# A hybrid decoder layer on eight cores: sine table, sample tile and modulation rows in another order

## The edit

The first sine table (`table(0, ...)`) leaves its places between the last copies of `hT`: its first step comes behind them, its other three behind ScalarE's DMA issues of `U`. VectorE computes the sample tile's columns of `hT` (`sample`) between the products and the writes of the last LC group, through scratch in the buffer of the fourth table. Each modulation row from 1 on stands earlier in the order of bank 7, on TensorE, ScalarE and GpSimd; row 7 stands where row 6 stood. The load of row 2's weights no longer waits for the DMAs of U's second tile, and the first of the two `wGM` loads stands behind the load of row 6's weights and the work of row 4.

```diff
--- before.py
+++ after.py
@@ -84,7 +84,7 @@
 PROW_AT = PAIR_AT + 16384
 
 
-B7 = ["states", "row0", "row1", "past0", "row2", "fin0", "past1", "row3", "past2", "row4", "fin1", "past3", "row5", "row6", "fin2", "row7",
+B7 = ["states", "row0", "row1", "row2", "past0", "row3", "fin0", "past1", "row4", "past2", "row5", "fin1", "past3", "row6", "row7", "fin2",
       "fin3", "finp"]
 B7_AT = {name: n + 1 for n, name in enumerate(B7)}
 def stage_s5(nc, K):
@@ -145,7 +145,7 @@
     prow = at(nc, "fin_p_rows", [32, 128], F32, PROW_AT)
     wvt = at(nc, "wvt", [128, 2048], F32, PAIR_AT)
     wv = [wvt[:, i * 512:(i + 1) * 512].rearrange("p (s a b) -> p s a b", s=2, a=16) for i in range(4)]
-    smt = [wvt[:, i * 512:(i + 1) * 512].rearrange("p (k n j) -> p k n j", k=4, j=8) for i in range(2)]
+    smt = [EE[:, 3, 1, i * 512:(i + 1) * 512].rearrange("p (k n j) -> p k n j", k=4, j=8) for i in range(2)]
     mk = run(PAIR_AT + 8192)
     modT = mk("modT", [128, 16, 17]); bg1 = mk("bg1", [128, 24])
     acol = mk("acol", [128, 3, 16]); ang = mk("ang", [128, 2, 16])
@@ -348,7 +348,6 @@
                     e.wait_ge(s_b7, B7_AT["row0"])
                 elif j == 2:
                     e.wait_ge(s_b7, B7_AT["row1"])
-                    U_landed(e, 1)
                 elif j == 4:
                     e.wait_ge(s_sps, 4)
                 else:
@@ -397,22 +396,24 @@
             load_w(1)
             row(0)
             load_b(1)
-            for q in range(4):
+            for q in range(2):
                 K_windows(q)
+            load_w(2)
             row(1)
-            load_w(2)
             load_b(2)
+            for q in range(2, 4):
+                K_windows(q)
             load_w(3)
-            load_w(4)
             row(2)
             load_b(3)
+            load_w(4)
             load_w(5)
             row(3)
             load_b(4)
-            load_gm(1)
             load_w(6)
             row(4)
             load_b(5)
+            load_gm(1)
             load_w(7)
             row(5)
             load_b(6)
@@ -663,19 +664,20 @@
             proj(1, 1)
             la(0)
             proj(1, 2)
+            row(1)
             k_window(2)
             proj(1, 3)
             k_window(3)
             proj(1, 4)
-            row(1)
             la(1)
             proj(2, 0)
             proj(2, 1)
-            past(0)
             la(2)
             proj(2, 2)
             proj(2, 3)
             proj(2, 4)
+            row(2)
+            past(0)
             y(0, 0)
             y(0, 1)
             la(3)
@@ -683,7 +685,7 @@
             y(0, 2)
             proj(3, 1)
             y(0, 3)
-            row(2)
+            row(3)
             proj(3, 2)
             y(0, 4)
             la(4)
@@ -694,14 +696,14 @@
             fin_rows(0)
             y(0, 7)
             past(1)
-            row(3)
+            row(4)
             y(1, 0)
             y(1, 1)
             la(5)
             y(1, 2)
             past(2)
             y(1, 3)
-            row(4)
+            row(5)
             y(1, 4)
             y(1, 5)
             la(6)
@@ -709,17 +711,16 @@
             fin_rows(1)
             y(1, 7)
             past(3)
-            row(5)
+            row(6)
             y(2, 0)
             y(2, 1)
             la(7)
             y(2, 2)
             y(2, 3)
-            row(6)
+            row(7)
             for j in range(4, 8):
                 y(2, j)
             fin_rows(2)
-            row(7)
             for j in range(7):
                 y_inner(3, j)
             for j in range(7):
@@ -785,8 +786,6 @@
                         square(4 * (b + 1) + k - 1)
                     if b < 3 and k == 4:
                         root(b + 1, 4)
-                    if b == 3 and half:
-                        table(0, k - 4)
 
             def la(i):
                 hf, q = 1 - i // 4, i % 4
@@ -882,6 +881,7 @@
             root(4, 1)
             u_evict(0, 2)
             block_evict(3, 1)
+            table(0, 0)
             u_evict(0, 3)
             u_evict(0, 4)
             for hf in range(2):
@@ -889,26 +889,29 @@
                 e.wait_ge(s_lps, 8)
                 e.wait_ge(s_kps, 2)
                 e.dma_start(out=U[:, 1, hf, :], in_=uT[0][32:64, 4 * hf:4 * hf + 4, :]).then_inc(s_U[0], 16)
+            for i in range(1, 4):
+                table(0, i)
             k_window(0)
             u_evict(1, 0)
             k_window(1)
             u_evict(1, 1)
             u_evict(1, 2)
+            row(1)
             k_window(2)
             u_evict(1, 3)
             k_window(3)
             u_evict(1, 4)
-            row(1)
             for i in range(4):
                 table(1, i)
             u_evict(2, 0)
             u_evict(2, 1)
-            past(0)
             for i in range(4):
                 table(2, i)
             u_evict(2, 2)
             u_evict(2, 3)
             u_evict(2, 4)
+            row(2)
+            past(0)
             for i in range(4):
                 table(3, i)
             y(0, 0)
@@ -1052,7 +1054,7 @@
                 wp_products(g)
                 wp_write(g)
 
-            def lc_group(jg):
+            def lc_products(jg):
                 e.wait_ge(s_wp, 8)
                 e.wait_ge(s_v, n)
                 if jg == 0:
@@ -1062,11 +1064,17 @@
                     e.wait_ge(s_lc, 4 * jg)
                 for k, (A_, C_) in enumerate(((APr, CTr), (APi, CTi), (APr, nCTi), (APi, CTr))):
                     done(e.tensor_tensor(wv[k], p2(A_, 2 * jg + 1), w2(C_[:]), ALU.mult))
+
+            def lc_write(jg):
                 for ri in range(2):
                     e.wait_ge(s_v, n - 2 + 2 * ri)
                     for gi in range(2):
                         sl = slice(gi * 64, (gi + 1) * 64)
                         e.tensor_tensor(LC[sl, 2 * jg:2 * jg + 2, ri, :, gi * 16:(gi + 1) * 16], wv[2 * ri][sl], wv[2 * ri + 1][sl], ALU.subtract).then_inc(s_lc, 1)
+
+            def lc_group(jg):
+                lc_products(jg)
+                lc_write(jg)
 
             def k_turned(b):
                 bank = pb[3].rearrange("p (q h g r) -> p q h g r", q=2, h=2, r=4)
@@ -1128,8 +1136,6 @@
                 frac(Ff, FB, FI)
 
             def sample():
-                e.wait_ge(s_v, n)
-                e.wait_ge(s_lc, 16)
                 for h in range(2):
                     e.wait_ge(s_trs, 1 + h)
                     gs_ = modT[:, 8 + 4 * h:12 + 4 * h, 1:17].unsqueeze(3).to_broadcast([128, 4, 16, 8])
@@ -1215,8 +1221,9 @@
             lc_group(2)
             k_turned(1)
             diag(4, 1)
-            lc_group(3)
+            lc_products(3)
             sample()
+            lc_write(3)
             table_angle(1)
             table_angle(2)
             e.wait_ge(s_mo[0], 16)
```

## The program it belongs to

```python
def decoder_layer(x, c, h0_re, h0_im, conv_past, p):
    mod = jax.nn.silu(c) @ p['w_ada'] + p['b_ada']
    shift_m, scale_m, gate_m, shift_f, scale_f, gate_f = jnp.split(mod[:, None, :], 6, axis=-1)
    h = rms_norm(x, p['norm1_g']) * (1 + scale_m) + shift_m
    z = h @ p['w_in']                       # [s5_u | gm_u | gm_v | g_a | g_b]
    ...
    y5, h_re, h_im = s5_scan(s5_u, h0_re, h0_im, ...)   # h[t] = a_bar * h[t-1] + b_bar u[t], complex
    za = jax.nn.gelu(y5.astype(x.dtype)) @ p['w_s5_glu'] + p['b_s5_glu']
    y_a = za[..., :D_MODEL] * jax.nn.sigmoid(za[..., D_MODEL:])
    yg, v_rows = gmlp_gate(jax.nn.gelu(gm_u), jax.nn.gelu(gm_v), ...)
    y_b = yg @ p['w_gm_out']
    merged = jax.nn.sigmoid(g_a) * y_a + jax.nn.sigmoid(g_b) * y_b
    x = x + gate_m * (merged @ p['w_out'])
    h2 = rms_norm(x, p['norm2_g']) * (1 + scale_f) + shift_f
    f, conv_new = conv_ffn(h2, conv_past, p['w_up'], p['w_conv'], p['b_conv'], p['w_down'])
    x = x + gate_f * f
    return x, h_re, h_im, conv_new, v_rows
```

## Baseline

| | before |
|---|---|
| time of the kernel, median of 3 runs | 1114.73 us (1111.68 to 1115.25) |
| the profiled execution: its time, its span | 1111.52 us, 1110.0 us |
| span of the cores | 1099.6 to 1110.0 us |
| TensorE / VectorE / ScalarE / GpSimd busy | 91% / 67% / 47% / 27% |
| granted TensorE clock, 152 to 184 us, 184 to 217 us, 217 to 240 us | 0.79, 0.75, 0.80 |
| TensorE busy in the same stretches | 23.78, 18.99, 12.13 us |
| VectorE busy in the same stretches | 27.29, 31.32, 3.58 us |
| mean busy share of the 16 DMA engines in the same stretches | 0.61, 1.04, 0.46 |
| one 1 MB row load on GpSimd's queue, issue to landing, median of 4 (wad), of 2 (w_row) | 11.7 us, 20.3 us |
| four steps of one sine table on ScalarE (at 131.67 us) | 1.15, 1.15, 1.04, 1.15 us |

### Profiler output for the unedited kernel

One profiled execution on the slowest core, in us unless ns is written; L12 is line 12 of the kernel. 1 busy time (PEld: TensorE's weight loads), 2 busy tenths in 40 slices (PEclk: granted clock), 3 DMA queues, 4 the chain that ended last, 5 costly groups with the idle time before them and its releaser, 6 DMA issues. The chain is left out here.

```text
span 1110.0 us, 18901 instructions; the slowest of 8 cores (1099.6 to 1110.0 us)
## 1 busy us (share of the span) xinstructions
PE 1006.8 (91%) x6520; PEld 533.7 (48%) x6520; DVE 738.6 (67%) x1191; ACT 522.9 (47%) x745; POOL 299.4 (27%) x272
## 2 busy tenths in 40 slices
PE   5489767569999999999998999999999999998996
PEld 5477333236555544444444444444444555554443
DVE  5788798725666455555797877775327999996222
ACT  6488565442444454544455544443114555542211
POOL 1002203342000201110210555543224454442222
PEclk9999987788999999999999999999999999999999
DMA  9973139879000614461896999972335553530222
GB/s 158 218 171 93 42 67 161 141 114 133 1 2 10 68 39 72 56 125 39 263 262 159 184 139 129 130 102 39 114 114 114 77 71 50 82 45 12 103 107 95
DMA packets 133035, 113.80 MB, mean 103 GB/s; under 512 B 33796, under 2 KB 119588, under 8 KB 132876
## 3 DMA queue, kind: packets, MB, share of 16 engines
q0 software_dynamic: 102576, 52.47, 37.7%
q1 hardware_dynamic: 30076, 59.97, 17.3%
q10 hardware_dynamic: 288, 0.14, 0.1%
HBM read 142.83 MB, written 19.41 MB: 146 GB/s over the span
## 5 line engine op out<-in xcount | busy, mean ns | idle before, releaser
L2055 PE MATMUL pp<-hT,gy_region 128*128 128x512 bf16 (+1 forms) x1376 | 300.6, 378 | 2.5 <-PEq L1757 1.4
L2055 PEld LDWEIGHTS pp<-hT,gy_region 128*128 128x128 bf16 x1376 | 132.6, 97 | 162.3 <-issue 3.7
L2067 PE MATMUL pp<-wdn,aT 128*128 128x512 bf16 x748 | 162.0, 379 | 0.0
L1966 POOL TENSOR_TENSOR aT<-Cg,Cv 128x1024 bf16<-128x1024 f32 (+1 forms) x44 | 103.3, 2349 | 158.7 <-DVE Cv L2164 95.7
L2067 PEld LDWEIGHTS pp<-wdn,aT 128*128 128x128 bf16 x748 | 73.3, 98 | 88.1 <-issue 0.3
L2118 ACT ACTIVATE junk<-x1t 128x1024 bf16<-128x1024 f32 x17 | 18.0, 1057 | 139.6 <-POOL x1t L1978 139.6
L2091 ACT ACTIVATE Cv<-pp,bcv,wc 128x1024 f32<-128x1024 f32 (+1 forms) x44 | 53.0, 1204 | 62.5 <-PE pp L2055 62.5
L2091 ACT ACTIVATE Cg<-pp,bcv,wc 128x1024 f32<-128x1024 f32 (+1 forms) x44 | 53.0, 1204 | 52.0 <-PE pp L2055 52.0
L1978 POOL TENSOR_TENSOR x1t<-x1t,yt 128x512 f32<-128x512 f32 x34 | 43.0, 1264 | 124.9 <-DVE yt L2207 124.9
L1695 DVE SCALAR_TENSOR_TENSOR tB<-tB,tZ 128x512 f32<-128x512 f32 (+1 forms) x40 | 24.5, 611 | 71.5 <-ACT tZ L1580 71.5
L1510 PE MATMUL pp<-hT,wga 128*128 128x512 bf16 (+1 forms) x320 | 65.4, 347 | 0.0
(11 more groups left out here) (353 smaller groups left out, 1847.3 us busy)
## 6 DMA issues: line engine op xcount, KB each, us to landing
gy_region<-w_up POOLq DMA_DIRECT2D x44, 512.0 KB, 7.8
wad<-w_ada POOLq DMA_DIRECT2D x10, 1024.0 KB, 14.5
xt<-x SPq DMA_DIRECT2D x17, 512.0 KB, 7.4
x1t<-x_scratch SPq DMA_DIRECT2D x17, 512.0 KB, 3.2
y<-x1t SPq DMA_DIRECT2D x17, 512.0 KB, 2.6
wdn<-w_down POOLq DMA_DIRECT2D x8, 704.0 KB, 8.5
xtB<-x SPq DMA_DIRECT2D x9, 512.0 KB, 8.7
x_scratch<-xtB SPq DMA_DIRECT2D x9, 512.0 KB, 10.2
```

What stands on the lines that cost most here:

```text
L1966: e.tensor_tensor(aT[:, i, 0:m], Cg[n % 2][:, 0:m], Cv[n % 2][:, 0:m], ALU.mult).then_inc(s_at, 1)
L2055: ins = e.matmul(ps[:, c0:c0 + n_], W[:, k, half, :], h2T[:, k, t0 + c0:t0 + c0 + n_], start=(k == 0), stop=(k == 7))
L2067: ins = e.matmul(ps[:, h * 512:(h + 1) * 512], aT[:, kc, loc:loc + 128], wdn[:, kc, h * 512:(h + 1) * 512], start=(kc == 0), stop=(kc == 21))
```

## On the chip

New time over old: 1.0035, so close to no change.

| | before | changed |
|---|---|---|
| time of the kernel, median of 16 runs | 1113.14 us | 1117.18 us |
| ratio to before | | 1.0035, 95% interval 1.0022 to 1.0047 |
| profiled execution: span of the slowest core | 1110.0 us (core 3) | 1115.9 us (core 0) |
| first matmul of the stage behind the barrier, slowest core | 239.32 us | 242.89 us |
| the same, mean of the eight cores | 235.8 us | 236.9 us |

The kernel is slower by about 4 us. The slowest core of one profiled execution enters the next stage 3.57 us later than before; in the mean of its eight cores it is 1.1 us.

A forecast was written before the change was run, and what follows sets the result against it. The first stage was taken to end in a 22 us tail behind VectorE, with TensorE bounding what follows. Barrier from 239.3 to near 229 us, 10 less about 1.5: 1114.7 - 8.7 = 1106 us, range 1101 to 1113.

The forecast's parts named there:

- The middle: First stage, K windows to VectorE's last product: window 2 about 6 us later, last product about 222 rather than 217.4, losing 4.5 us.
- the front: Stage start, sine table and LC writes out of the way: TensorE's 3.12 us wait goes, first unit gains about 1 us.
- the gelus 5 us late: Row 2 and past 0 ahead of the last table: gelus 5 us late, VectorE held at unit 4.
- The tail: After VectorE's last product: 8.04 us weight wait nearly vanishes, row 7 near 212 us, barrier near 229 rather than 239.3.
- an allowance of 1.5: Taken off the 10 us gain at the barrier: about 1.5 us for a late weight load or a colder clock.
- The adverse case: K windows behind GpSimd hold later units over 12 us, row 7's bias queues behind wGM; barrier 244, 1119 us; slower 0.09.
- later stages keep what the first one loses: Behind the barrier: what follows is bound by TensorE and keeps the first stage's gain, 8.7 us.

## Afterwards

### Why the prediction was wrong

The forecast was 1106 us, a gain of 8.7; the kernel became 0.35% slower, 1117.18 against 1113.14 us.

**The main cause of the measured outcome** is the place of row 1 on GpSimd. The change put row 2's weight load, row 1's addition and write and the next bias load ahead of GpSimd's copies of K windows 2 and 3 (1.2 and 1.6 us, each the input of eight matmuls on TensorE), and row 1's product ahead of window 2 on TensorE. TensorE then stands for 6.14 to 6.20 us on all eight cores (the hold, in what follows), and everything behind it in the stage slides. Three measurements show it. The changed kernel with nothing but the two copies put first again took 1107.45 us (ratio to before 0.9945, interval 0.9925 to 0.9965). The kernel before with nothing but row 1's move took 1118.80 us (1.0062, 1.0042 to 1.0081). And the first sine table and sample tile alone took 1114.29 us (1.0008, 0.9989 to 1.0028). So with the copies first the other moves win some 6 us, and the hold takes 10 (0.9%). Alone in the kernel before it took 0.62%, some 7 us: VectorE's last unit ended 6.4 us later there, and the time from it to the next stage was as before (20.7 us against 20.5). Why it costs more among the other moves is not shown.

**The middle: mechanism right, size wrong.** The forecast named this hold and let window 2 come 6 us later, and from there only 4.5 us later at VectorE's last unit. On the slowest cores window 2 came at 135.19 instead of 124.85 us (10.3 later), and the last unit ended at 229.3 instead of 217.4 (11.9 later). This is the step that failed first: the cost of the hold, 11.9 us at the last unit where 4.5 were put. It missed three things:

- The delay at window 2 was more than the wait. Of its 10.3 us 6.2 are the wait for GpSimd's copy, 1.9 row 1's own product, and by 2.2 row 1 started later than window 2 had before (127.09 against 124.85); in the means of the cores 9.2 us, with 1.2 for the last. The forecast had the front win 1 us at the first unit. But ScalarE had the DMA issues of U and three steps of the first table ahead of its next copies, TensorE waited 4.86 us for one of them, and with the front alone unit 0 began 0.6 us later than before.
- TensorE came out of each such wait at the lower clock. The table below has the granted clock.
- The hold did not fade. VectorE hid a part of it at unit 1, since it was still busy with unit 0. In the means of the cores the changed kernel is 4.4 us behind the one with the copies first at unit 1 (138.3 against 133.9) but 7.9 at unit 4 (178.6 against 170.7) and 7.5 at unit 7 (213.8 against 206.3). Unit 4's sums stand on TensorE behind blocks of the last tile's projection and products that wait for the first gelus; VectorE waited for them 5.3 us in the mean, 1.6 with the copies first. The forecast let the 6 us at window 2 shrink to 3 at unit 5 and named nothing that would take them up.

Stretches of the changed kernel's slowest core: start and end, length, busy time of TensorE, its weight loads, VectorE, ScalarE and GpSimd in us with the number of instructions, then granted clock, DMA share and GB/s:

```profile
115.50:120.00 4.50, 0.00 (x0) 0.00 (x0) 4.29 (x4) 4.41 (x5) 0.00 (x0) 0.80 0.33 79
120.00:124.00 4.00, 3.72 (x10) 1.44 (x11) 0.22 (x2) 1.10 (x3) 0.00 (x0) 0.50 0.00 0
129.00:135.00 6.00, 0.00 (x0) 0.00 (x0) 5.89 (x7) 0.58 (x1) 4.73 (x5) 0.74 0.51 70
135.00:139.00 4.00, 3.81 (x16) 1.96 (x17) 3.48 (x6) 1.01 (x1) 1.63 (x1) 0.53 1.02 175
139.00:142.50 3.50, 3.07 (x30) 2.18 (x29) 0.80 (x1) 3.08 (x5) 0.00 (x0) 1.00 0.03 5
```

In both stretches without a matmul the clock falls, and the 4 us behind each are granted 0.50 and 0.53 of full speed, 1.2 of 2.4 GHz; from 139 us on it is 1.00 again. Eight matmuls of a projection block take 3.57 and 3.24 us there and 1.89 at full clock, so each wait costs another 1.4 to 1.7 us on that block, and 0.4 to 0.7 on the smaller group beside it (window 2 takes 1.01 us instead of 0.61, unit 0's sums 1.79 instead of 1.09). The kernel before paid for one such wait here too (3.12 us, then a block of 3.32); the one for window 2 is the new one. "TensorE: Matmul & The Clock Gate" of the Trainium skill ("What's actually happening") names the same two states, 1.2 and 2.4 GHz, the lower after idling; the trace agrees.

**Row 2 and past 0 ahead of the last table.** The forecast had the gelus 5 us late; in the mean of the cores the first came 11.0 us late (165.3 against 154.3). Most of that is the hold at window 2: with the two copies first it came at 157.9. The last copy of the third tile ended at 160.35 us and the table began at 165.33 on the slowest core, so the order holds ScalarE for 5 us. But with this order undone alone the first gelu came only 1.2 us sooner and the stage ended only 0.5 us sooner. The kernel took 1114.22 us (1.0000, 0.9981 to 1.0019), 0.35% less than the changed kernel, so the order does cost something, less than the hold; where, the profiled execution does not show. With the two copies put first, undoing this order as well gave 1105.79 us against 1107.45, with overlapping intervals of the ratio; this stays open.

**The tail: half of the expected gain.** The forecast had each weight load asked for 6 to 12 us sooner, row 7 come without a wait near 212 us, and 7 us from VectorE's last unit to the barrier, against 21.9 before, so nearly 15 gained. Measured are 13.6, so 8.4 gained. The step that failed is the end of the wait for weights: the wait of 8.04 us for row 6's weights became one of 7.15 us for row 7's. The loads of rows 2 and 3 were asked for 8.4 and 5.7 us sooner in the mean of the cores, but those of rows 6 and 7 0.4 us sooner and 0.3 us later than before (row 7: 199.9 us against 199.6), since the delay of the middle had used it up. And a sooner request alone would not have ended the wait. With the two copies put first row 7's weights were asked for 9.5 us sooner than in the changed kernel, and TensorE still waited 8.2 us for them in the mean (6.6 in the changed kernel).

On the slowest core they were asked for at 204.72 and let TensorE go at 225.39; on the way stood the load of the next stage's weights issued at 200.54 (wGM, 1 MB). With that load put behind row 7's weights TensorE's wait for them went. In its place ScalarE's copy of row 7 waited 2.9 to 4.1 us for row 5's write, TensorE 4.2 to 5.4 us for the gelus behind it, and row 7's addition 4.8 to 8.2 us for its bias where it had been 2.0 to 4.5, and the kernel took 1116.10 us (1.0033, 1.0004 to 1.0062). What was won is the work behind the last wait: 24.0 us from row 6's product to the next stage before (239.32 - 215.29), 17.5 from row 7's after it (242.89 - 225.39).

**The sum.** On the slowest cores: 11.9 lost in the middle, 8.4 won in the tail, 3.6 lost; forecast were 4.5 lost, 15 won, and an allowance of 1.5 (10.3 less 1.5 is 8.8, where the forecast has 8.7). In the means of the eight cores it is 10.3 lost and 9.2 won, so this one profiled execution shows 1.1 of the 4 us that the median has. With the two copies first the means are 2.8 lost and 9.0 won: the tail's gain is there with and without the hold. The adverse case that the forecast named, windows held behind GpSimd by over 12 us and a late tail, is nearly what happened, and the forecast gave a slower kernel 0.09. That later stages keep what the first one loses held in the means, 1.1 us at the barrier and 1.1 in the span. On the slowest cores it was 3.57 and 5.9 us, and the 2.3 behind the barrier were not followed.

### What to carry to other kernels

Before an operation is moved sooner on one engine, write out for every engine that serves it what stands behind it in that engine's program: a chain of issue, addition, write and load that hung on nothing became the wait of the engine that bounds the stage. A small job that a busy engine needs (here a copy of 1.2 us) belongs ahead of a long chain whose result nobody needs soon. And a delay early in a pipeline should be carried to its end at full length; the unit that hides a part of it is not the one that pays.

### What the runs showed of the hardware that was not expected

- A wait of 6 us cost TensorE some 1.7 us more behind it (3.24 us for a block of 1.89, 1.01 for a group of 0.61): the granted clock was 0.74 in the wait, 0.53 in the 4 us behind it and 1.00 from 139 us on.
- A transfer on GpSimd's queue took longer behind another big one. A 1 MB row load took 12.4 us in the changed kernel's tail, the next, behind a wGM load, 20.5 us. A bias of 34 KB, issued behind both, held GpSimd for 12.05 us on the slowest core of the changed kernel, and 11.33 us on a core of the kernel with the wGM load moved.
- From 129 us on GpSimd's TENSOR_TENSOR additions and products of 17 x 512 f32 elements took 1.26 to 2.22 us in the changed kernel, as long as its copies of 128 x 1024 bf16 elements, 1.18 to 1.63 us.
